# Moving 21 of 31 block-inversion steps from VectorE to GpSimd in a chunked RWKV-7 scan

### What is the reference?

```python
def step(S, inp):
    r_t, w_t, k_t, v_t, a_t, b_t = inp
    sa = jnp.einsum('bhij,bhj->bhi', S, a_t)
    S = S * w_t[:, :, None, :] + sa[..., None] * b_t[:, :, None, :] + v_t[..., None] * k_t[:, :, None, :]
    y = jnp.einsum('bhij,bhj->bhi', S, r_t)
    return S, y
...
S, y = lax.scan(step, S0, seq)
```

### What was edited?

GpSimd takes steps 0 to 20 of half 1 as one uninterrupted loop that starts when the block's transpose `N_in1` is there. VectorE no longer has any elimination in chunks 1 to 4. In chunk 5, behind the eviction of chunk 6's Gram matrix and ahead of the two uses of the finished inverse and of `S_add` of chunk 5, it waits for GpSimd's last step and does steps 21 to 30 in one piece. Half 0 stays as it was.

```diff
+        HALF_GONE = 21
...
@@ gpsimd
-                for f in range(2):
+                def corner_zero(f):
...
+                corner_zero(0)
+                N, W = elim[1], inv[1][:, :].rearrange("p (t s) -> p t s", t=32)
+                eng.wait_ge(vector_steps, e.at("N_in1"))
+                for j in range(HALF_GONE):
+                    left, done = 31 - j, j + 1
+                    pr = prod[1][:, 0:left * done].rearrange("p (t s) -> p t s", t=left)
+                    eng.wait_ge(pool_steps, e.mine())
+                    eng.tensor_tensor(pr, bcast(N[:, 32 * j + j + 1:32 * j + 32], 2, done), bcast(W[:, j, 0:done], 1, left), ALU.mult).then_inc(pool_steps, e.step())
+                    eng.wait_ge(pool_steps, e.mine())
+                    eng.tensor_tensor(W[:, j + 1:32, 0:done], W[:, j + 1:32, 0:done], pr, ALU.add).then_inc(pool_steps, e.step(f"part1_{j}"))
+                corner_zero(1)
...
@@ vector
-                        eng.wait_ge(vector_steps, e.mine() if j > first else e.at(f"N_in{f}") if j == 0 else e.at(f"gone{f}_{j - 1}"))
+                        if f and j == HALF_GONE:
+                            eng.wait_ge(pool_steps, e.at(f"part1_{j - 1}"))
+                        else:
+                            eng.wait_ge(vector_steps, e.mine() if j > first else e.at("N_in0") if j == 0 else e.at(f"gone{f}_{j - 1}"))
...
-                FIRST = (0, 4, 8, 11, 14, 17, 20, 23, 27, 31)
...
-                    elif n < 6:
-                        eliminate(1, FIRST[2 * n - 2], FIRST[2 * n - 1])
                     elif n == 6:
                         corner_out(1)
                     if n + 1 < NCH:
                         grams(n + 1)
-                    if 0 < n < 5:
-                        eliminate(1, FIRST[2 * n - 1], FIRST[2 * n])
-                    elif n == 5:
+                    if n == 5:
+                        eliminate(1, HALF_GONE, 31)
                         eng.wait_ge(vector_steps, e.at("gone1_30"))
                         blocks_out(1, 1)
```

### What did one profiled run look like?

The page is one execution under the profiler, slowest core; times in us unless marked ns, Lnnn a source line. Parts: engine busy times, 40 slices in busy tenths (PEclk is TensorE's granted clock), DMA queues, the critical chain, the costliest instruction groups (busy, mean ns, idle before and its releaser), DMA issues.

```text
span 2837.4 us, 49571 instructions
## 1 busy us (share of the span) xinstructions
PE 2739.5 (97%) x20804; PEld 2596.9 (92%) x20804; DVE 1525.2 (54%) x2771; ACT 853.4 (30%) x1841; POOL 593.6 (21%) x295
## 2 busy tenths in 40 slices
PE   8999979899999999999999998898999999999998
PEld 7989758799999999999998896787999999999998
DVE  7684697856333333333477747878563333333334
ACT  4362355424111111111324624454331111111112
POOL 2111300223222222222221131003322222222223
PEclk9999969999999999999999998799999999999999
DMA  5102200322111111111231021013221111111111
GB/s 164 38 25 70 95 9 21 119 72 83 45 45 52 46 45 45 45 45 45 78 108 30 27 90 65 9 31 125 80 64 45 45 45 45 45 53 53 45 45 60
DMA packets 57740, 163.20 MB, mean 58 GB/s; under 512 B 9520, under 2 KB 24368, under 8 KB 56752
## 3 DMA queue, kind: packets, MB, share of 16 engines
q1 hardware_dynamic: 54064, 151.59, 16.7%
q0 software_dynamic: 3456, 8.45, 1.0%
HBM read 137.20 MB, written 21.77 MB: 56 GB/s over the span
## 4 chain that ended last, share of the span: by engine, by line
PE 80%; DVE 12%; ACT 5%; issue 2%; DMA 0%; SPq 0%; DVEq 0%; ACTq 0%
PE bank L1690 23%; PE bank L1692 22%; PE bank L1691 22%; ACT a_scores L674 2%; DVE a_stats L1141 1%; DVE a_scores L1138 1%; PE bank L2093 1%; PE bank L1949 1%; DVE a_stats L1143 1%; PE bank L2014 1%; DVE act_low L1027 1%; DVE proj L1220 1%; PE bank L2079 1%; PE bank L2005 1%; PE bank L2090 1%
## 5 line engine op out<-in xcount | busy, mean ns | idle before, releaser
L1690 PE MATMUL bank<-act_high,w_high 128*128 128x344 f32 x3504 | 1142.6, 326 | 20.3 <-DVE act_low L1027 12.5
L1692 PE MATMUL bank<-act_high,w_low 128*128 128x344 f32 x3504 | 1122.5, 320 | 0.0
L1691 PE MATMUL bank<-act_low,w_high 128*128 128x344 f32 x3504 | 1121.5, 320 | 0.0
L509 POOL TENSOR_TENSOR w_low<-w_raw,w_high 128x1024 fp32r<-128x1024 f32 x200 | 493.2, 2472 | 1747.6 <-ACT w_high L610 1743.5
L1690 PEld LDWEIGHTS bank<-act_high,w_high 128*128 128x128 f32 x3504 | 661.9, 189 | 39.9 <-POOL w_low L509 17.4
L1691 PEld LDWEIGHTS bank<-act_low,w_high 128*128 128x128 f32 x3504 | 660.7, 189 | 5.0 <-issue 2.4
L1692 PEld LDWEIGHTS bank<-act_high,w_low 128*128 128x128 f32 x3504 | 661.6, 189 | 0.0
L1638 DVE TENSOR_TENSOR resid<-bank,resid 128x344 f32<-128x344 f32 x528 | 270.5, 516 | 210.3 <-PE bank L1692 210.3
L610 ACT CAST w_high<-w_raw 128x1024 fp32r<-128x1024 f32 x200 | 206.5, 1043 | 527.8 <-PE bank L1692 526.8
L1690 PE MATMUL bank<-f_mid_high,w_high 128*128 128x344 f32 x1056 | 341.0, 323 | 4.0 <-DVE resid L1638 4.0
L1692 PE MATMUL bank<-f_mid_high,w_low 128*128 128x344 f32 x1056 | 339.6, 322 | 0.0
(11 more groups left out here) (274 smaller groups left out, 2801.4 us busy)
## 6 DMA issues: line engine op xcount, KB each, us to landing
w_raw<-wts SPq DMA_DIRECT2D x200, 512.0 KB, 3.7
resid<-x SPq DMA_DIRECT2D x3, 1376.0 KB, 9.2
att_high_keep<-a_high_tmp SPq DMA_DIRECT2D x8, 516.0 KB, 2.8
att_keep<-proj SPq DMA_DIRECT2D x8, 516.0 KB, 2.6
act_high<-att_high_keep POOLq DMA_DIRECT2D x2, 2064.0 KB, 9.1
act_low<-att_keep POOLq DMA_DIRECT2D x6, 688.0 KB, 4.9
x_keep<-resid SPq DMA_DIRECT2D x3, 1376.0 KB, 6.5
o_y<-resid SPq DMA_DIRECT2D x2, 1376.0 KB, 5.7
```

What stands on the lines that cost most here:

```text
L509: eng.tensor_tensor(wl[s][:, :], raw[s][:, :], wh[s][:, :].bitcast(F32), ALU.subtract).then_inc(w_low, 1)
L1690: mm(out, wh[s][:, wcols], act_h, start=start, stop=False)
L1691: mm(out, wh[s][:, wcols], act_l, start=False, stop=False)
L1692: return mm(out, wl[s][:, wcols], act_h, start=False, stop=stop)
```

### How long did it take before?

| | |
|---|---|
| median time | 2839.36 us |
| profiled execution: time, span | 2839.17 us, 2837.4 us |
| TensorE matmuls, busy | 2739.5 us (97%) |
| VectorE busy | 1525.2 us (54%) |
| ScalarE busy | 853.4 us (30%) |
| GpSimd busy | 593.6 us (21%) |
| elimination on VectorE, multiplies (L1300) | 124 of mean 341 ns, 42.3 us |
| elimination on VectorE, adds (L1302) | 124 of mean 343 ns, 42.6 us |

### What did the forecast say?

The prediction took TensorE to set the pace in chunks 1 to 4 and to stall about 4.9 us in chunk 5; two layers: 2839.4 + 9.8 = 2849.2 us, with a little more 2850 us, range 2846 to 2860.

### Did it help?

The edit hardly moved the run time (+0.48%).

The changed kernel takes 2854.09 us (median of 5, 2848.34 to 2855.18) against 2839.36 us: ratio 1.0048, 95% interval 1.0037 to 1.0059. It is slower by 14.7 us. The profiled execution took 2854.78 us, with a span of 2853.0 us; the rows of before come from one with a span of 2837.4 us, 15.6 us shorter.

A forecast was written before the change was run, and what follows sets the result against it.

The forecast's parts named there:

- Chunks 1 to 4 gain nothing, because TensorE sets their pace: Chunks 1 to 4: TensorE is busy for all 7.18 us, VectorE's 6.80 us fit beside it, so no gain.
- The ten steps delay the state by 6.7 us, 1.84 us are absorbed, 4.9 us remain: Chunk 5: steps 21 to 30 make its state 6.7 us later; TensorE stands still about 4.9 us per layer.
- Nothing later in the scan wins it back: Scan after chunk 5: none of the stall of about 4.9 us per layer is recovered.
- GpSimd is ready near 453 us, well before the 466.4 us at which it has to be: GpSimd's 42 operations, free from about 425 us: 20 us plus overhead, ready near 453 us, needed by about 466.4 us.
- A little for slower VectorE operations beside GpSimd, or for a lower clock after the stall: Allowance on the total for VectorE slowed beside busy GpSimd or a lower clock after the stall: 2849.2 becomes 2850 us.
- the part of the range that was meant for a late GpSimd: Upper end of the range, to 2860 us: short rows or contention could use up GpSimd's margin.
- The rival, that TensorE's modelled spans hide waits for VectorE in chunks 1 to 4: Chunks 1 to 4 each shed 1.6 us, 6.4 against 4.9 us of stall per layer, giving 2836 us; faster 0.05.

### Why was the prediction right?

The main cause: the change puts ten elimination steps (6.7 us on VectorE) in one block between the eviction of a Gram matrix and the state update of chunk 5, and TensorE, which has other work for only 1.84 us past the point at which that update used to be done, stands idle for 4.89 us in each layer and then runs the start of chunk 6 at half of its clock, which costs 1.75 us more. Doing the ten steps in one block on VectorE with no work on GpSimd gives the same hole (4.83 us) and a kernel at 2849.9 us against 2839.7 us; keeping GpSimd's 21 steps but spreading the ten over chunks 4 and 5 gives 2840.5 us against 2839.7 us.

- **Chunks 1 to 4 gain nothing, because TensorE sets their pace: right.** They take 29.86 us together before and after, in both layers, although VectorE's load in chunk 2 fell from 6.99 to 2.14 us. The removed steps had filled waiting time.
- **The ten steps delay the state by 6.7 us, 1.84 us are absorbed, 4.9 us remain: right.** Chunk 5 grew by 4.89 us in both layers. With 26 steps on GpSimd and five (2.8 us) left in the block, TensorE's wait is 0.94 us, about what 2.8 us less the same room gives.
- **Nothing later in the scan wins it back: right.** Chunks 7 to 14 take 65.24 and 65.30 us before, 65.31 and 65.23 us after.
- **GpSimd is ready near 453 us, well before the 466.4 us at which it has to be: right.** It ended at 452.14 us, and VectorE's first remaining step began at 467.19 us. Its 42 operations took 26.5 us, where VectorE does the same 21 steps of half 0 in 16.65 us (390.88 to 407.53 us), 1.6 times as long. The Trainium skill, "GPSIMD Engine Reference", section "Key points", calls VectorE "structurally ~2× faster" for elementwise work; the trace agrees in direction, at 1.6.
- **A little for slower VectorE operations beside GpSimd, or for a lower clock after the stall, lifts 2849.2 to 2850 us: the mis-sized term.** It was given 0.8 us. The clock alone costs 1.75 us in each layer, 3.5 us together. With the wait filled by 20 matmuls whose result nobody reads, the wait stays, chunk 6 falls from 9.16 to 7.40 us, and the kernel takes 2849.1 us, 9.8 us over the kernel before beside it: the sum that the prediction had without that term. That the two agree to 0.1 us is in part luck, as the stretches outside the scans differ by some 3 us from trace to trace. The other half of the term, a slower VectorE, costs nothing here: in the changed kernel's trace its state update takes 0.43 to 0.45 us in chunks 0 to 2, while GpSimd works, and with 26 steps on GpSimd, where one such update takes 0.89 us, chunks 1 to 4 still take 29.86 us. The measured 2854 us lies in the part of the range that was meant for a late GpSimd; GpSimd was not late, and it is the clock that took the time.
- **The rival, that TensorE's modelled spans hide waits for VectorE in chunks 1 to 4: did not happen.** It gave each of them 1.6 us of gain, a figure that stood on no row; not one of these chunks became shorter.

The two scans account for 13.9 us of the 15.6 us between the profiled spans, 13.3 us of it in chunks 5 and 6. Chunk 0 is 0.3 us longer in each; its time moves between 8.66 and 9.16 us from trace to trace with the moment at which the clock rises from half to full speed (mean granted clock 0.83 at 8.66 us, 0.81 at 8.89 us in the kernel before, 0.76 at 9.16 us in the changed one). The remaining 1.7 us lie outside the scan and within what traces differ by there: over eight kernels the first scan begins 424.2 to 426.8 us after the start, the stretch between the two scans lasts 1281.2 to 1284.0 us and the one behind the second 890.7 to 892.4 us. The one execution of the changed kernel at 2848.34 us has no trace and is not explained.

### What carries over to other kernels?

Before work is taken from an engine, read whether the next engine ever waits for it: here VectorE was 94% busy in chunk 2 (6.99 of 7.40 us) and yet TensorE did not wait for it, so the freed time was worth nothing. Small dependent steps are harmless when they fill gaps and costly as one block ahead of an update that another engine waits for; compare the block's length with the time between that update and its first use. And add to a wait of TensorE what the clock takes after it: here 1.4 to 1.75 us, which is more than the shorter of the two waits (0.94 us) cost by itself.

### What did the runs show of the hardware?

**The clock after a short wait.** With 26 steps on GpSimd and five left in the block, TensorE waited 0.94 us behind 7.60 us in which it was busy throughout at full clock. The granted clock was still 1.00 in the wait itself and 0.56 in the 3.73 us of work behind it; chunk 6 was 1.4 to 1.5 us longer, in both layers. Filling the wait with four matmuls (1.09 us busy) kept the clock at 1.00 and took the kernel from 2846.7 to 2840.7 us. After the wait of 4.89 us the loss was 1.75 us, hardly more, so between these two the length of the wait counted little. Idle stretches of 0.2 us did nothing: TensorE is idle for 0.23 us in chunk 6 of the kernel before and for 0.21 us behind the fill of 20 matmuls, and the granted clock of both stretches is 1.00. Why 0.94 us suffices is open. The Trainium skill, "TensorE: Matmul & The Clock Gate", Part 1, says that the throttled clock is the default and that activity releases it, and its table has two levels; the rows at 0.50 and 1.00 agree with the levels, 1.2 and 2.4 GHz.

**GpSimd beside VectorE.** In the changed kernel GpSimd's step of 247 elements took 0.79 us at 438.99 us, beside VectorE's state update, with two operands in SBUF (0.43 us), and the VectorE operation after it; it took 0.60 us at 447.99 us, while VectorE was idle. In other traces the update starts while a GpSimd step is under way, and VectorE pays instead. This is from the kernel with 26 steps on GpSimd, second layer:

```profile
1850.64 0.68 POOL L575 TENSOR_TENSOR c_T<-c_T,c_NT 128x255 f32<-128x255 f32 x1
...
1850.71 0.89 DVE L1430 TENSOR_TENSOR c_S<-c_S,c_P_end 128x256 f32<-128x256 f32 x1
```

The update takes 0.89 us, where it takes 0.42 to 0.43 us in the kernel before, beside an idle GpSimd. The operation just ahead of it, with one operand in PSUM (`bank`), keeps its 0.42 us in both. The Trainium skill, "GPSIMD Engine Reference", section "Specifications", names contention with VectorE instructions that have two SBUF inputs; the trace agrees, with 0.19 us on GpSimd's side and up to 0.47 us on VectorE's. Neither reached the kernel's time: chunks 1 to 4 together take 29.85 to 29.87 us in every trace, with GpSimd's steps or without.
